# Six experts fixed by number, the base sum on the gather queue, and loads of the overflow loop released by slot

**Profiler page.** One profiled execution on the slowest core, in us unless ns is written; L12 is line 12 of the kernel. 1 busy time (PEld: TensorE's weight loads), 2 busy tenths in 40 slices (PEclk: granted clock), 3 DMA queues, 4 the chain that ended last, 5 costly groups with the idle time before them and its releaser, 6 DMA issues.

```text
span 1369.9 us, 14470 instructions
## 1 busy us (share of the span) xinstructions
PE 1221.0 (89%) x4800; PEld 621.9 (45%) x4800; DVE 448.1 (33%) x1454; ACT 270.3 (20%) x642; POOL 152.9 (11%) x125
## 2 busy tenths in 40 slices
PE   7999999999899999999959999897979898897950
PEld 3444556866644446455524444343434334343420
DVE  3200433256634003266413333222222323222216
ACT  2101223356610004123001111111111111111110
POOL 1000000000000000000012222121111212121113
PEclk9999999999999999999989999998999989899985
DMA  9212023610002542403489999999999999998634
GB/s 342 66 62 83 13 99 122 216 62 1 1 0 76 210 154 92 146 31 144 185 327 318 365 384 383 381 388 364 375 349 377 359 365 347 364 359 304 218 110 184
DMA packets 72194, 298.83 MB, mean 218 GB/s; under 512 B 10432, under 2 KB 17728, under 8 KB 47440
## 3 DMA queue, kind: packets, MB, share of 16 engines
q1 hardware_dynamic: 56240, 257.19, 48.5%
q0 software_dynamic: 15904, 41.01, 11.4%
HBM read 281.90 MB, written 33.03 MB: 230 GB/s over the span
## 4 chain that ended last, share of the span: by engine, by line
PE 72%; DMA 10%; DVE 7%; issue 5%; SPq 4%; ACT 3%; DVEq 0%; POOLq 0%; ACTq 0%
PE proj L1175 19%; PE proj L756 13%; PE outp L1183 9%; DMA wgu<-in_w_up 6%; PE proj L983 4%; PE proj L1006 4%; PE proj L1050 3%; PE tran L1159 3%; PE proj L859 2%; PE proj L1072 2%; PE proj L869 2%; SPq L512 2%; PE tran L726 2%; SPq L516 1%; DVE nmax L1783 1%
## 5 line engine op out<-in xcount | busy, mean ns | idle before, releaser
L1175 PE MATMUL proj<-wgu,xgT 128*64 128x512 f32 (+1 forms) x1024 | 346.6, 624 | 58.6 <-issue 50.3
L1175 PEld LDWEIGHTS proj<-wgu,xgT 128*64 128x64 f32 (+1 forms) x1024 | 134.5, 169 | 238.1 <-issue 237.5
L756 PE MATMUL proj<-ring,xT 128*128 128x512 f32 (+1 forms) x448 | 186.6, 572 | 3.6 <-DMA ring<-in_w_in 2.7
L1183 PE MATMUL outp<-wdown,eactT 128*64 128x512 f32 (+1 forms) x512 | 171.8, 599 | 1.9 <-ACT eactT L1542 1.9
L756 PEld LDWEIGHTS proj<-ring,xT 128*128 128x128 f32 x448 | 84.5, 193 | 91.7 <-issue 84.9
L2058 DVE TENSOR_TENSOR eact<-egate,proj 128x256 f32<-128x256 f32 x47 | 19.8, 421 | 291.2 <-ACT egate L1536 291.2
L1183 PEld LDWEIGHTS outp<-wdown,eactT 128*64 128x64 f32 (+1 forms) x512 | 62.0, 163 | 77.4 <-issue 74.4
L649 POOL DMA_INDIRECT xg<-x_rows,gidx x49 | 50.7, 1035 | 402.1 <-DVE snext L1956 255.4
L655 POOL DMA_INDIRECT sum_rows<-ysb,scur x47 | 76.0, 1617 | 174.6 <-DVE ysb L2046 63.4
L1536 ACT ACTIVATE egate<-proj 128x256 f32<-128x256 f32 x47 | 18.1, 384 | 370.0 <-PE proj L1175 370.0
L2046 DVE TENSOR_SCALAR ysb<-outp,wcur 128x512 f32<-128x512 f32 x47 | 35.3, 751 | 118.3 <-PE outp L1183 118.2
(11 more groups left out here) (289 smaller groups left out, 1255.7 us busy)
## 6 DMA issues: line engine op xcount, KB each, us to landing
wgu<-in_w_gate SPq DMA_DIRECT2D x64, 1024.0 KB, 13.3
wgu<-in_w_up SPq DMA_DIRECT2D x64, 1024.0 KB, 34.0
wdown<-in_w_down SPq DMA_DIRECT2D x64, 1024.0 KB, 34.2
ring<-in_w_in SPq DMA_DIRECT2D x5, 2048.0 KB, 16.1
ring<-in_w_xkv SPq DMA_DIRECT2D x4, 2048.0 KB, 8.1
ring<-in_w_out SPq DMA_DIRECT2D x2, 2048.0 KB, 13.8
ring<-in_w_xq SPq DMA_DIRECT2D x2, 2048.0 KB, 12.6
ring<-in_w_xo SPq DMA_DIRECT2D x2, 2048.0 KB, 8.7
```

The costliest lines, as they stand in the source:

```text
L756: last = mm(pp[b][:, 0:W_COLS[c]], xT[:, k, t * P:(t + 1) * P], w[:, k, :], start=(k == 0), stop=(k == KD - 1))
L1175: last = mm(hps[rows, :], xgT[:, k, rows], gu[i % SLOTS][:, :, k, :], start=(k == 0), stop=(k == KD - 1))
L1183: last = mm(yps[m][rows, :], eactT[:, k, rows], wdown[i % SLOTS][:, k, m * 512:(m + 1) * 512], start=(k == 0), stop=(k == 1))
```

**Old kernel.**

| what | value |
|---|---|
| median of 3 (lowest to highest) | 1372.43 us (1370.04 to 1375.41) |
| the profiled execution's own time | 1371.76 us |
| its span in the profile | 1369.9 us |
| TensorE matmuls busy | 1221.0 us (89%) |
| VectorE, ScalarE, GpSimd busy | 448.1, 270.3, 152.9 us |
| moved by DMA | 298.83 MB, mean 218 GB/s |
| scatters into the sum | 47, one for each step |

**Task.**

```python
def moe(x, ...):                       # x: 512 tokens x 1024, 64 experts, top 8, FF 256
    scores = jax.nn.sigmoid(xf @ w_router)
    top_e = ...                        # 4 of 8 groups, then the 8 best experts of each token
    w = w / w.sum(-1, keepdims=True) * ROUTED_SCALE
    # for each expert e, on the tokens that chose it:
    y = (jax.nn.silu(h @ w_gate[e]) * (h @ w_up[e])) @ w_down[e]
    acc = acc.at[tok].add(y * wt[:, None])
    shared = (jax.nn.silu(xf @ ws_gate) * (xf @ ws_up)) @ ws_down
    return routed + shared
x = layer_norm(DN_ALPHA * x + moe(x, ...))
```

**Modification.** Experts 0 to 5 now take the first six places, so SyncE issues the weights of 4 and 5 by number as soon as the slots that the shared expert used are free. GpSimd's queue, not SyncE's, writes the base sum. The loop of ten steps turns three times instead of four; after it come nine single steps, light and heavy in turn, written out. Number and kinds of the steps are the same: 30 heavy and 17 light. The last two experts' loads wait for a count that ScalarE raises when the step that last used their slot is through, not for a step number tied to the loop's own. GpSimd's step is split into gather and scatter, and each step's result is handled with its own number.

```diff
 SLOTS = 7
-FIXED = 4
+FIXED = 6
 TURN = ["L", "H", "L", "H", "H"] * 2
-TURNS = 4
-KINDS = ["H"] * FIXED + TURN * TURNS + ["L"] + ["H", "H"]
+TURNS = 3
+MORE = ["L", "H"] * 4 + ["L"]
+KINDS = ["H"] * FIXED + TURN * TURNS + MORE + ["H", "H"]
 LAST = len(KINDS) - 2
+SINGLES = FIXED + len(TURN) * TURNS
...
         sp.wait_ge(*chunk_used(("xo", 1)))
         load_up(3, 3)
         load_down(3, 3)
+        sp.wait_ge(*chunk_used(("sgu", 0)))
+        load_up(4, 4)
+        load_up(5, 5)
         sp.wait_ge(routed, 1)
         load_down(2, 2)
-
+        sp.wait_ge(*chunk_used(("sdn", 0)))
+        load_down(4, 4)
+        load_down(5, 5)
         sp.wait_ge(list_ready, 1)
-        e = item(4)
-        sp.wait_ge(*chunk_used(("sgu", 0)))
-        load_up(4, e)
-        sp.wait_ge(*chunk_used(("sdn", 0)))
-        load_down(4, e)
-        e = item(5)
-        load_up(5, e)
-        load_down(5, e)
-        for t in range(TT):
-            sp.wait_ge(base_ready, t + 1)
-            sp.dma_start(sum_dram[t * P:(t + 1) * P, :], xres[:, t, :]).then_inc(base_saved, 16)
+        e = item(6)
+        load_down(6, e)
         sp.wait_ge(base_saved, 16 * TT)
-        e = item(6)
         load_up(6, e)
-        load_down(6, e)
         for i in range(SLOTS, NE - 2):
             e = item(i)
             sp.wait_ge(h_done, STEP_OF[i - SLOTS] + 1)
...
         with sp.Fori(0, n_last) as j:
             for b in range(2):
                 e = sp.value_load(itabi[0:1, DS(j * 4 + (2 * (LAST + b)), 1)], min_val=0, max_val=NE - 1)
-                sp.wait_ge(h_done, j * 2 + (LAST - 1 + b))
+                sp.wait_ge(late_up_free, j * 2 + (1 + b))
                 sp.sem_inc(sp_turn, 1)
                 load_up(NE - 2 + b, e)
-                sp.wait_ge(y_done, j * 2 + (LAST - 1 + b))
+                sp.wait_ge(late_down_free, j * 2 + (1 + b))
                 sp.sem_inc(sp_turn, 1)
                 load_down(NE - 2 + b, e)
 
...
         for b in range(2):
             pool.wait_ge(idx_ready, b + 1)
             gather(b)
-        pool.wait_ge(base_saved, 16 * TT)
-
-        def one_step(n):
+        for t in range(TT):
+            pool.wait_ge(base_ready, t + 1)
+            pool.dma_start(sum_dram[t * P:(t + 1) * P, :], xres[:, t, :]).then_inc(base_saved, 16)
+
+        def rows_in(n):
 
             pool.wait_ge(xgT_done, n.at(1, 1))
             pool.wait_ge(idx_ready, n.at(1, 3))
             pool.sem_inc(pool_turn, 1)
             gather(n.parity)
-            if n.number >= 1:
-                pool.wait_ge(y_act, n.at())
-                pool.wait_ge(y_dve, n.at())
-                if n.number >= 2:
-                    pool.wait_ge(scattered[n.parity], n.at(8, -8 * n.parity))
-                pool.sem_inc(pool_turn, 1)
-                scatter(1 - n.parity)
+
+        def rows_out(n):
+
+            pool.wait_ge(y_act, n.at(1, 1))
+            pool.wait_ge(y_dve, n.at(1, 1))
+            if n.number == 0:
+                pool.wait_ge(base_saved, 16 * TT)
+            else:
+                pool.wait_ge(scattered[1 - n.parity], n.at(8, 8 * n.parity))
+            pool.sem_inc(pool_turn, 1)
+            scatter(n.parity)
 
         for n in range(FIXED):
-            one_step(Step(n))
+            rows_in(Step(n))
+            if n >= 1:
+                rows_out(Step(n - 1))
         with pool.Fori(0, TURNS) as j:
             for b in range(len(TURN)):
-                one_step(Step(FIXED + b, j, len(TURN)))
-        one_step(Step(LAST - 1))
+                rows_in(Step(FIXED + b, j, len(TURN)))
+                rows_out(Step(FIXED + b - 1, j, len(TURN)))
+        for n in range(SINGLES, LAST):
+            rows_in(Step(n))
+            rows_out(Step(n - 1))
+        rows_out(Step(LAST - 1))
         pool.wait_ge(list_ready, 1)
         n_last = pool.value_load(itabi[0:1, ITEMS:ITEMS + 1], min_val=1, max_val=MAX_LAST)
         with pool.Fori(0, n_last) as j:
-            for b in range(2):
-                one_step(Step(LAST + b, j, 2))
-        pool.wait_ge(y_act, n_last * 2 + LAST)
-        pool.wait_ge(y_dve, n_last * 2 + LAST)
-        pool.wait_ge(scattered[LAST % 2], n_last * 16 + 16 * (LAST // 2))
-        pool.sem_inc(pool_turn, 1)
-        scatter(1 - LAST % 2)
+            rows_in(Step(LAST, j, 2))
+            rows_in(Step(LAST + 1, j, 2))
+            rows_out(Step(LAST, j, 2))
+            rows_out(Step(LAST + 1, j, 2))
...
-        one_step(KINDS[LAST - 1], Step(LAST - 1), KINDS[LAST - 2], Step(LAST - 2))
+        for n in range(SINGLES, LAST):
+            one_step(KINDS[n], Step(n), KINDS[n - 1], Step(n - 1))
...
         def y_half(n):
 
-            buf = 1 - n.parity
-            act.wait_ge(y_done, n.at())
-            if n.number >= 3:
-                act.wait_ge(scattered[buf], n.at(8, -8 - 8 * buf))
-            act.wait_ge(w_ready, n.at())
-            nc.scalar.activation(ysb[buf][:, 0:512], op[0][:, :], ACT.Copy, scale=wcur[buf][:, 0:1]).then_inc(y_act, 1)
-
-        def one_step(n):
+            b = n.parity
+            act.wait_ge(y_done, n.at(1, 1))
+            if n.number in down_freed:
+                act.sem_inc(late_down_free, down_freed.count(n.number))
+            if n.number >= 2:
+                act.wait_ge(scattered[b], n.at(8, -8 * b))
+            act.wait_ge(w_ready, n.at(1, 1))
+            nc.scalar.activation(ysb[b][:, 0:512], op[0][:, :], ACT.Copy, scale=wcur[b][:, 0:1]).then_inc(y_act, 1)
+
+        up_freed = [STEP_OF[NE - 2 - SLOTS], STEP_OF[NE - 1 - SLOTS], LAST, LAST + 1]
+        down_freed = up_freed
+        assert min(up_freed) > SINGLES
+
+        def one_step(n, before=None):
 
             act.wait_ge(h_done, n.at(1, 1))
+            if n.number in up_freed:
+                act.sem_inc(late_up_free, up_freed.count(n.number))
             nc.scalar.activation(egate[:, :], pp[0][:, 0:FF], ACT.Silu).then_inc(egate_ready, 1)
             act.wait_ge(xgT_done, n.at(1, 2))
             half_T()
-            if n.number >= 1:
-                y_half(n)
+            if before is not None:
+                y_half(before)
             act.wait_ge(eT_done, n.at(1, 1))
             nc.scalar.activation(eactT[:, :, :], sp_[0][:, 0:2 * P].rearrange("p (k t) -> p k t", k=2), ACT.Copy).then_inc(eT_ready, 1)
 
         act.wait_ge(xgT_done, 1)
         half_T()
         for n in range(FIXED):
-            one_step(Step(n))
+            one_step(Step(n), Step(n - 1) if n else None)
         with act.Fori(0, TURNS) as j:
             for b in range(len(TURN)):
-                one_step(Step(FIXED + b, j, len(TURN)))
-        one_step(Step(LAST - 1))
+                one_step(Step(FIXED + b, j, len(TURN)), Step(FIXED + b - 1, j, len(TURN)))
+        for n in range(SINGLES, LAST):
+            one_step(Step(n), Step(n - 1))
+        y_half(Step(LAST - 1))
         act.wait_ge(list_ready, 1)
         n_last = act.value_load(itabi[0:1, ITEMS:ITEMS + 1], min_val=1, max_val=MAX_LAST)
         with act.Fori(0, n_last) as j:
-            for b in range(2):
-                one_step(Step(LAST + b, j, 2))
-        y_half(Step(LAST, n_last, 2))
+            one_step(Step(LAST, j, 2))
+            one_step(Step(LAST + 1, j, 2), Step(LAST, j, 2))
+            y_half(Step(LAST + 1, j, 2))
```

More of the change, by code:

```diff
@@ L439, in build @@
     base_ready, base_saved, w_ready = sem("base_ready"), sem("base_saved"), sem("w_ready")
+    late_up_free, late_down_free = sem("late_up_free"), sem("late_down_free")
     sum_in = [sem(f"sum_in{t}") for t in range(TT)]
@@ L2037, in y_half, with one_step @@
         def y_half(n):
[L2039 to L2048, removed]
+            b = n.parity
+            if n.number >= 2:
+                dve.wait_ge(scattered[b], n.at(8, -8 * b))
+            V.tensor_copy(scur[b][:, :], smid[b][:, 0:1])
+            V.tensor_copy(wcur[b][:, :], smid[b][:, 1:2]).then_inc(w_ready, 1)
+            dve.wait_ge(w_ready, n.at(1, 1))
+            dve.wait_ge(y_done, n.at(1, 1))
+            V.tensor_scalar(ysb[b][:, 512:1024], op[1][:, :], wcur[b][:, 0:1], None, ALU.mult).then_inc(y_dve, 1)
+        def one_step(n, before=None):
             b = n.parity
@@ L2070, in _ @@
         for n in range(FIXED):
-            one_step(Step(n))
+            one_step(Step(n), Step(n - 1) if n else None)
         with dve.Fori(0, TURNS) as j:
             for b in range(len(TURN)):
-                one_step(Step(FIXED + b, j, len(TURN)))
-        one_step(Step(LAST - 1))
+                one_step(Step(FIXED + b, j, len(TURN)), Step(FIXED + b - 1, j, len(TURN)))
+        for n in range(SINGLES, LAST):
+            one_step(Step(n), Step(n - 1))
+        y_half(Step(LAST - 1))
         last_n = dve.value_load(itabi[0:1, ITEMS:ITEMS + 1], min_val=1, max_val=MAX_LAST)
         with dve.Fori(0, last_n) as j:
-            for b in range(2):
-                one_step(Step(LAST + b, j, 2))
-        y_half(Step(LAST, last_n, 2))
+            one_step(Step(LAST, j, 2))
+            one_step(Step(LAST + 1, j, 2), Step(LAST, j, 2))
```

(1 more changed line is left out.)

**Outcome.** Run time went down by 0.85%.

The changed kernel takes 1358.2 us (median of 5, 1356.72 to 1362.37) against 1371.68 us (median of 5, 1369.43 to 1375.41) for the kernel before. The ratio is 0.9915, 95% interval 0.9899 to 0.993: about 12 us faster, less than half of the 27 us that were forecast, though the time lies in the stated range of 1333 to 1362 us. The profiled execution took 1362.37 us, the slowest of the five; its span is 1360.5 us.

A forecast was written before the change was run, and what follows sets the result against it. The prediction took the DMA transfers of expert weights to set the time. The last up projection would start 31 us earlier, 9 us of it from the start; less 4 us for slots, 27 us: 1345 us, range 1333 to 1362.

The forecast's parts named there:

- The stream starts earlier, 9 us.: Start of the expert stream: fixed numbers and base sum on the other queue bring 6.5 us plus 2.8 us of up weights.
- TensorE's 13 us wait for the third gather is only slack.: Start of the experts' steps: TensorE's 13 us wait goes too, but this only gives slack, counted as no gain.
- The end: two experts issued earlier and light steps spread out, 22 us.: Stream's end, dry near 1262 us: last two experts follow at once, so last up projection starts near 1276, not 1307, start included.
- The release by slot alone brings 3 us.: Last two experts' loads: releasing by slot without spreading light steps brings only 3 us, as TensorE is busy there.
- the 4 us that were taken off for this: First six heavy steps: slots come free one by one, so 4 us are taken off the 31 us gain.
- An overflow or stalls that make it slower.: Last loop: over 24 heavily loaded experts overflow, two more steps and waiting add 38 us, 1383 us; slower had chance 0.10.

**Why the prediction got the direction right and the gain more than twice too large.**

The main cause of the gain is the start of the experts' steps, not their end. With the whole start put back (weights of experts 4 and 5 after the list, base sum behind them on SyncE's queue, third gather held until it is saved), the changed kernel took 1371.5 us, ratio 1.0006 to the kernel before, where with its own start it has 0.9915. Of these 0.91 points, letting the third gather go alone gave 0.42 (1365.6 us, ratio 0.9964), 5.8 us; the earlier weights and the base write gave the other 0.49, 6.7 us. (Microseconds of such differences are those of the ratios, since each kernel was timed beside the kernel before.) In the kernel before, letting only the gather go gave 0.41 points too (1365.1 us). That the time, 1358.2 us, lies within the stated range is luck: the gather, counted as nothing, made up for a part of the end that did not come.

**The stream starts earlier, 9 us.** The direction held, the measured size is 6.7 us. The stream even resumed earlier than forecast, at 685.7 us instead of near 691 and 12.0 us ahead of the kernel before. With only the weights of 4 and 5 late the ratio was 0.9939, 3.3 us behind the changed kernel, and with only the base sum back on SyncE's queue 0.9931, 2.2 us behind; the intervals of both overlap that of the changed kernel, so how the 6.7 us divide is not resolved. The step that was too simple is that bytes gained at the start stay gained. With those weights 18 us late the stream resumed 6.1 us later, but the load of item 8 (the ninth expert in the list) came at 701.7 us instead of 701.0, for it waits until TensorE has used a slot.

**TensorE's 13 us wait for the third gather is only slack.** This was wrong; it was put at nothing and is worth 5.8 us. The chain in the kernel before runs from the base sum (saved at 696.6 us) over the gather (landed near 706.3 us) to the first down projection, which ends at 713.4 us; the down weights that reuse its slot are issued at 713.38 us, and everything later in SyncE's queue stands behind them. In the changed kernel that issue is at 699.46 us. While all seven slots are full, a later TensorE makes the loads later. The wait also cost TensorE 2.4 us more, as the granted clock fell to 0.50 in it. Nor is the wait worth its whole length: with the start of before otherwise kept, a free gather put TensorE 13.6 us ahead up to step 15, and 5.4 us were left at step 16, where TensorE waited for weights again.

**The end: two experts issued earlier and light steps spread out, 22 us.** This was wrong, and it is most of the miss: with the start put back, the new end brought nothing that can be measured (ratio 1.0006). The prediction took 1262 us, where the mean DMA share fell, for the time by which the weights of all experts but the last two (items 62 and 63) had landed. But in the kernel before the up weights of item 61 landed at 1279.5 us, 33.2 us after their issue, and TensorE's step 44, the third from last, which needs them, started at 1279.57 us after a wait of 1.55 us. In the changed kernel they landed at 1270.8 us, and step 44 started at 1270.88 us after a wait of 2.23 us. In all nine profiles it starts within 0.15 us of that landing. Issued earlier, the last up weights did land 17 us earlier (1290.3 instead of 1307.3 us; some 1273 were forecast), but TensorE came to them only at 1298.26 us. From step 44 to the last up projection it is 28.0 us before and 27.4 us after, or 25.7 us in the five other kernels that release by slot, where TensorE's clock did not fall: two steps at TensorE's own pace, which earlier loads cannot shorten beyond the 2.96 us wait for the last weights. The order was tried by itself: with the last six steps as before the kernel took 1359.7 us, ratio 0.993, at the edge of the changed kernel's interval (0.9899 to 0.993). The release was tried too: by step number 1362.1 us, ratio 0.9936, with a wait of 3.14 us for the last weights back.

The Trainium skill, "DMA: Bandwidth & Descriptors", section "Why a DMA increments its semaphore by 16 and not by 1", says that a DMA runs on up to 16 engines that finish independently, and only the full count means that all data has landed. The trace agrees as far as it goes: the up weights of item 61 were issued at 1246.28 us, the mean share was 0.48 from 1260 to 1270 us, and they landed at 1279.5 us. Which engine was last no run here shows.

**The release by slot alone brings 3 us.** The trace agrees in size (2.96 us of wait gone, 3.14 us back when undone, though that profile is of an execution of 1370.8 us), and so does the ratio when it was undone (0.21 points, 2.9 us), but the intervals overlap. Yet release and new order together brought nothing, neither with the old start (1.0006) nor with the old start and a free gather (0.9964, where the kernel before with a free gather has 0.9959). What ate the 3 us I have not isolated. The traces offer one thing: with six heavy steps first, each load waits for one slot, and from 700 to 850 us the kernel with the old start moved 350 GB/s against 366 GB/s in the kernel before, 2.4 MB by then. It made up a part elsewhere: over 640 to 1250 us it was 0.9 MB behind, an estimated 2.6 us at 366 GB/s; its step 44 began 4.9 us later. That is near the 4 us that were taken off for this, but no run tried the first six steps alone.

**An overflow or stalls that make it slower.** Did not happen; there are still 47 scatters, one for each step.

**What to carry to other kernels.**

A falling mean DMA share says that some engines are idle, not that the last transfer has landed; read the end of a stream from the transfers' time to landing and the step that waits for them, and count what the consumer must still do from there, since that is what no earlier load can shorten. Where loads wait for slots, a stall of the consumer delays the loads as well, so it is not slack just because the stream is the limit on average; here it was worth about what was left of it when the stream next bound. And look for waits that stand in an engine's program ahead of more than they guard: here one line moved in GpSimd's program gave half of the gain.

**What was not expected of the hardware.**

A load can land long after the DMA engines' mean share has fallen. In the kernel before the share was 0.48 from 1260 to 1270 us, yet the up weights issued at 1246.28 us landed only at 1279.5 us. In the changed kernel SyncE's last expert load was issued at 1257.84 us and landed 36.3 us later, at 1294.1 us, while the share was 0.41 from 1280 to 1290 us and 0.32 from 1290 to 1300 us. A tail of that length was not in the sum.

The wait for the third gather cost TensorE clock as well. In the kernel before TensorE stood still for 13.2 us, and from 700 to 710 us the granted clock was 0.50 of full speed, the lower of its two levels. The transposes and the down projection behind the wait:

```profile
706.37 1.97 PE L1159 MATMUL tran<-c,xg 128*128 128x128 f32 x8 [13.19 <-DMA xg<-x_rows,gidx]
708.13 5.22 PE L1183 MATMUL outp<-wdown,eactT 128*128 128x512 f32 x8
```

and in the kernel before with its third gather set free:

```profile
694.75 1.16 PE L1160 MATMUL tran<-c,xg 128*128 128x128 f32 x8 [0.85 <-DMA xg<-x_rows,gidx]
695.75 3.60 PE L1184 MATMUL outp<-wdown,eactT 128*128 128x512 f32 x8
```

There the clock stayed at 1.00 from 700 to 710 us. From the first transpose to the end of the down projection the halt cost another 2.4 us.

And single executions differ by several microseconds: step 44 began at 1270.88 us in the changed kernel's profile (1362.37 us, median 1358.2) and at 1274.74 us in that of the kernel that differs from it only in the release of the last two experts' slots (1370.76 us, median 1362.07). A difference of that size has to be read from the medians of many executions.
